# The first block's opening: scale tiles in front of shift tiles, smaller constant loads, the scaled x on VectorE

## What was changed

The tiles come in the order 8, 9, 2, 3, 0, 1. `x` is loaded on SyncE's queue after the first two tiles. Of the constants only the identity and the ones are loaded first, in two loads, and the masks later, when the projection begins. The 1,024 values of `norm1_g` come as one row; TensorE spreads them over the partitions into two PSUM banks, and VectorE multiplies `x` by them between tiles 9 and 2, and later by the scale; GpSimd no longer takes part. The biases of the shift go to PSUM ahead of time, the shift of the first half is summed after the chunks of the second, and each half's last product is now the sum of the shift.

```diff
 ADA_SUBS = KC * ADA_TILES
-ADA_FRONT = (8, 9, 2, 0, 3, 1)
+ADA_FRONT = (8, 9, 2, 3, 0, 1)
 ADA_BACK = (4, 5, 6, 7, 10, 11)
...
     if not before:
+        p.fill("n1", 2, bank=6)
         for i in ADA_SUMMED:
...
         final_g = view(scr, 4864, D)
+        squares = view(work, 2072, 2048, "p (a n) -> p a n", a=TT)
         hT_all = hT[:, :, :].rearrange("p c t -> p (c t)")
+
+        n1_row = hT_all[0:1, 2 * NBLK:2 * NBLK + D]
...
                 load(k, name, i, a["ada_w"][n])
+                if i == 1:
+                    sp.dma_start(x[:, :, :], a["x"][0].rearrange("(a p) n -> p a n", a=TT)).then_inc(S("x_in"), 16)
...
             g.drain().then_inc(S("late_zero"), 1)
-
-            k = at(firsts[0], 0)
-            g.wait_ge(S("n1_in"), 16)
-            g.wait_ge(S("x_in"), 16)
-            g.sem_inc(S("held"), 1)
-            for half in range(2):
-                c = slice(half * NBLK, (half + 1) * NBLK)
-                gain = mod[:, D:2 * D][:, c]
-                g.wait_ge(*k.emptied("ada", ADA_FRONT.index(2 + half)))
-                g.tensor_tensor(gain, gain, rowp[:, R1["n1"]:R1["n1"] + D][:, c], ALU.mult)
-                g.drain()
-                for t in range(TT):
-                    g.tensor_tensor(h[:, t, c], x[:, t, c], gain, ALU.mult).then_inc(S("front_gained"), 1)
...
-            pe.wait_ge(S("const_in"), 16)
+            pe.wait_ge(S("const_in"), 32)
             pe.wait_ge(S("cond"), 1)
...
-                def shift_sums(half, i, last):
+                def shift_sums(half, i):
                     pe.wait_ge(S("ada_acc"), i + 1)
+                    pe.drain().then_inc(k.used_sem("ada", i), 1)
                     for fb, c, b in features(half):
                         m = mm(b, front_acc(half)[:, fb * P:(fb + 1) * P],
-                               ones[:, 0:1].broadcast_to([P, T]), start=False, stop=last, skip_group_check=True)
-                        if last and c % 2:
+                               ones[:, 0:1].broadcast_to([P, T]), start=False, stop=True, skip_group_check=True)
+                        if c % 2:
                             m.then_inc(k.fill_sem("hT", c // 2), 1)
-                    pe.drain().then_inc(k.used_sem("ada", i), 1)
-
-                def gained_half(half, last):
+
+                def gained_half(half):
...
                         for fb, c, b in features(half):
-                            m = mm(b[:, t * P:(t + 1) * P], h[:, t, c * P:(c + 1) * P], diag[:, t, :], start=False,
-                                   stop=(last and t == TT - 1), skip_group_check=True)
-                            if last and t == TT - 1 and c % 2:
-                                m.then_inc(k.fill_sem("hT", c // 2), 1)
+                            mm(b[:, t * P:(t + 1) * P], h[:, t, c * P:(c + 1) * P], diag[:, t, :], start=False,
+                               stop=False, skip_group_check=True)
...
                     if i == 0:
-                        pe.wait_ge(S("mod_bias"), 32)
+                        pe.wait_ge(S("mod_bias"), 48)
                         pe.sem_inc(S("held"), 1)
-                    if c_ == 1:
-                        gained_half(0, True)
+                        for half in range(2):
+                            pe.wait_ge(*k.free("n1", half))
+                            mm(k.bank("n1", half), ones[0:1, :], n1_row[:, half * NBLK:(half + 1) * NBLK], start=True,
+                               stop=True).then_inc(k.fill_sem("n1", half), 1)
                     if c_ < 2:
-                        shift_bias(c_)
                         pe.wait_ge(*k.landed("ada", i))
...
                         if c_ == 1:
-                            gained_half(1, False)
-                        shift_sums(c_, i, c_ == 1)
+                            shift_sums(0, i - 1)
+                        gained_half(c_)
+                        if c_ == 1:
+                            shift_sums(1, i)
                         continue
...
                     pe.drain().then_inc(k.used_sem("ada", i), 1)
+                    if i < 2:
+                        shift_bias(i)
                 if l:
...
             act.dma_start(hT_all[0:1, 0:2 * NBLK], a["ada_b"][0:1, 8 * NBLK:10 * NBLK]).then_inc(S("mod_bias"), 16)
-            act.dma_start(cst[:, :], a["const1"]).then_inc(S("const_in"), 16)
-            act.dma_start(x[:, :, :], a["x"][0].rearrange("(a p) n -> p a n", a=TT)).then_inc(S("x_in"), 16)
+            act.dma_start(n1_row, a["row1"][0:1, R1["n1"]:R1["n1"] + D]).then_inc(S("mod_bias"), 16)
+            act.dma_start(ident, a["const1"][:, C_ID:C_ID + P]).then_inc(S("const_in"), 16)
+            act.dma_start(ones, a["const1"][:, C_KEEP + P:C_KEEP + 2 * P]).then_inc(S("const_in"), 16)
             act.wait_ge(S("c_in"), 16)
...
-            act.dma_start(rowp[:, 0:D], a["row1"][0:1, 0:D].broadcast_to([P, D])).then_inc(S("n1_in"), 16)
+            def masks_in():
+
+                for c0, c1 in ((C_STRICT, C_KEEP + P), (C_KEEP + 2 * P, C_END)):
+                    act.dma_start(cst[:, c0:c1], a["const1"][:, c0:c1]).then_inc(S("masks_in"), 16)
...
             for t in range(TT):
-                front_deviation(x[:, t, :], h[:, t, :], t, EPS1_COL)
+                front_deviation(x[:, t, :], squares[:, t, :], t, EPS1_COL)
             for l in range(DEPTH):
...
+                if l:
+                    exp_a()
+
+                def ahead(name, first_, n=1):
+                    parts_ahead(firsts[l], 0, name, first_, n)
+
+                upper_tokens(k, "hT", "upper1", (2, 3) if l == 0 else range(4))
                 if l == 0:
                     upper_part(part(firsts[0], 0, "xbc", 1))
-                else:
-                    exp_a()
-
-                def ahead(name, first_, n=1):
-                    parts_ahead(firsts[l], 0, name, first_, n)
-
-                upper_tokens(k, "hT", "upper1", (2, 3) if l == 0 else range(4))
-                if l == 0:
                     act.dma_start(mem[:, :, :], a["mem"][0].rearrange("(a p) n -> p a n", a=TT))\
...
                     row1_in(0, D)
+                    masks_in()
                 ahead("xbc", 0)
...
+                def front_gains(half):
+
+                    c = slice(half * NBLK, (half + 1) * NBLK)
+                    v.wait_ge(*k.emptied("ada", ADA_FRONT.index(2 + half)))
+                    for t in range(TT):
+                        v.tensor_tensor(h[:, t, c], h[:, t, c], mod[:, D:2 * D][:, c], ALU.mult)\
+                            .then_inc(S("front_gained"), 1)
+
+                def front_n1():
+
+                    v.wait_ge(S("x_in"), 16)
+                    for half in range(2):
+                        c = slice(half * NBLK, (half + 1) * NBLK)
+                        v.wait_ge(*k.filled("n1", half))
+                        for t in range(TT):
+                            m = v.tensor_tensor(h[:, t, c], k.bank("n1", half), x[:, t, c], ALU.mult)
+                        m.then_inc(k.empty_sem("n1", half), 1)
+
+                def front_diag():
+
+                    v.wait_ge(S("const_in"), 32)
+                    v.wait_ge(S("front_deviation"), TT)
+                    v.reciprocal(RS[:, 0:TT], RR[:, 0:TT])
+                    v.drain()
+                    for t in range(TT):
+                        v.tensor_scalar(diag[:, t, :], ident, RS[:, t:t + 1], None, ALU.mult)\
+                            .then_inc(S("front_diag"), 1)
+
                 for i, c_ in enumerate(ADA_FRONT if l == 0 else ()):
+                    if c_ < 2:
+                        front_gains(c_)
                     v.wait_ge(*k.landed("ada", i))
...
                     m.then_inc(S("ada_acc"), 1)
-                    if c_ == 0:
-                        v.wait_ge(S("const_in"), 16)
-                        v.wait_ge(S("front_deviation"), TT)
-                        v.reciprocal(RS[:, 0:TT], RR[:, 0:TT])
-                        v.drain()
-                        for t in range(TT):
-                            v.tensor_scalar(diag[:, t, :], ident, RS[:, t:t + 1], None, ALU.mult)\
-                                .then_inc(S("front_diag"), 1)
+                    if i == 1:
+                        front_n1()
+                    if c_ == 2:
+                        front_diag()
...
                 if l == 0:
-                    v.wait_ge(S("const_in"), 16)
                     for t in range(TT):
...
                     v.wait_ge(S("par1_in"), 16)
+                    v.wait_ge(S("masks_in"), 32)
                     v.sem_inc(S("held"), 1)
...
                     if tap > 1:
```

More of the change, by code:

```diff
@@ L1701, in late_take @@
                         take(k, "late", j, mod[:, c * NBLK:(c + 1) * NBLK])
-                if l == 0:
-                    upper_part(part(firsts[0], 0, "xbc", 1))
-                else:
+                if l:
                     exp_a()
@@ L1712, in _ @@
                 if l == 0:
+                    upper_part(part(firsts[0], 0, "xbc", 1))
```

## The computation

```python
cond = jax.nn.silu(c)                               # c is (1, 1024)
for l in range(DEPTH):
    mod = cond @ ada_w[l] + ada_b[l]                # 6 x 1024 values
    sh1, sc1, g1, sh2, sc2, g2 = [m[:, None, :] for m in jnp.split(mod, 6, axis=-1)]
    h = rms_norm(x, norm1_g[l]) * (1.0 + sc1) + sh1 # x is (1, 256, 1024)
    proj = h @ w_in[l]
    ...
```

## Where the time went without the edit

| | before |
|---|---|
| time, median of 3 | 3310.36 us |
| the profiled execution: its time, its span | 3310.11 us, 3308.3 us |
| TensorE busy over the span | 3254.7 us (98%) |
| VectorE, ScalarE, GpSimd busy | 2438.5, 1580.8, 115.2 us |
| mean granted TensorE clock | 0.996 |
| first projection product (L908) starts | 54.57 us |
| the sum of one tile on TensorE (L1160, 2 products, in step) | 1.02 us |
| one split of a PSUM bank on VectorE (L2165, 512 columns) | 0.68 us |
| bytes loaded for `cst` / `x` / `norm1_g` row on 128 partitions | 704 / 1024 / 512 KB |

### Profiler output for the unedited kernel

How to read it: one execution, slowest core, us unless ns; L and a number is a source line. 1 busy time by engine, 2 the same in 40 slices (tenths; PEclk the granted TensorE clock), 3 DMA queues, 4 the chain that set the end, 5 groups by cost and what they waited for, 6 DMA issues and landing times.

```text
span 3308.3 us, 51202 instructions
## 1 busy us (share of the span) xinstructions
PE 3254.7 (98%) x20588; PEld 2884.9 (87%) x20588; DVE 2438.5 (74%) x3555; ACT 1580.8 (48%) x1899; POOL 115.2 (3%) x38
## 2 busy tenths in 40 slices
PE   8999999999999999999999999999999999999999
PEld 6889999888889899998888888888888888888887
DVE  6879996777887769985667777666667576666675
ACT  4544554333335544554444345455554454555553
POOL 1015000000000032000000000000000000000000
PEclk9999999999999999999999999999999999999999
DMA  9454567788784245675667675544445555434453
GB/s 379 173 196 181 203 247 277 270 280 288 278 290 173 103 167 190 218 267 214 217 214 239 236 267 200 198 163 149 166 163 187 189 196 200 164 146 164 157 191 140
DMA packets 172165, 689.67 MB, mean 208 GB/s; under 512 B 12396, under 2 KB 78724, under 8 KB 99223
## 3 DMA queue, kind: packets, MB, share of 16 engines
q1 hardware_dynamic: 167492, 663.86, 55.7%
q10 hardware_dynamic: 4436, 22.53, 1.9%
HBM read 650.66 MB, written 35.68 MB: 207 GB/s over the span
## 4 chain that ended last, share of the span: by engine, by line
PE 64%; DVE 2%; ACT 1%; DVEq 1%; issue 1%; ACTq 0%
PE ps L965 12%; PE ps L1361 10%; PE ps L1016 8%; PE ps L913 7%; PE ps L971 6%; PE ps L1023 4%; PE ps L919 4%; PE ps L935 3%; PE ps L941 1%; PE ps L1322 1%; PE ps L1048 1%; PE ps L960 1%; DVE weights_lower L2152 1%; PE ps L985 1%; ACT weights_upper L1630 1%
## 5 line engine op out<-in xcount | busy, mean ns | idle before, releaser
L1630 ACT ACTIVATE weights_upper<-weights 128x2048 fp32r<-128x2048 f32 x520 | 996.5, 1917 | 1472.2 <-issue 513.5
L2152 DVE TENSOR_TENSOR weights_lower<-weights,weights_upper 128x2048 fp32r<-128x2048 f32 x498 | 1139.2, 2289 | 481.7 <-ACT weights_upper L1630 476.6
L913 PE MATMUL ps<-hT_span,weights_upper 128*128 128x256 f32 x4352 | 548.2, 284 | 0.0
L913 PEld LDWEIGHTS ps<-hT_span,weights_upper 128*128 128x128 f32 x4352 | 531.6, 192 | 5.8 <-issue 4.4
L965 PE MATMUL ps<-hT_span,weights_upper 128*128 128x512 f32 x1664 | 397.3, 391 | 0.0
L965 PEld LDWEIGHTS ps<-hT_span,weights_upper 128*128 128x128 f32 x1664 | 305.8, 188 | 59.2
L919 PE MATMUL ps<-hT_span,weights_lower 128*128 128x256 f32 x2240 | 291.7, 283 | 2.3 <-DVE weights_lower L2152 2.3
L919 PEld LDWEIGHTS ps<-hT_span,weights_lower 128*128 128x128 f32 x2240 | 278.8, 192 | 2.7 <-DVE weights_lower L2152 2.7
L1361 PE MATMUL ps<-weights_upper,hidden_lower 128*128 128x512 f32 x1008 | 250.7, 391 | 0.0
L1361 PE MATMUL ps<-weights_upper,hidden_upper 128*128 128x512 f32 x1008 | 249.0, 389 | 0.0
L1361 PE MATMUL ps<-weights_lower,hidden_upper 128*128 128x512 f32 x1008 | 248.9, 389 | 0.0
(11 more groups left out here) (440 smaller groups left out, 4128.1 us busy)
## 6 DMA issues: line engine op xcount, KB each, us to landing
weights<-in_parts SPq DMA_DIRECT2D x264, 1024.0 KB, 4.8
weights<-in_experts SPq DMA_DIRECT2D x256, 1024.0 KB, 4.9
scr<-gates SPq DMA_DIRECT2D x32, 1024.0 KB, 8.4
work<-in_ada_s SPq DMA_DIRECT2D x96, 256.0 KB, 5.3
gates<-h SPq DMA_DIRECT2D x16, 1024.0 KB, 4.8
gates<-work SPq DMA_DIRECT2D x16, 1024.0 KB, 4.8
weights<-in_ada_w SPq DMA_DIRECT2D x6, 2048.0 KB, 14.3
scr<-in_ada_l SPq DMA_DIRECT2D x35, 256.0 KB, 5.7
```

The lines of the kernel that those rows point to most:

```text
L913: m = mm(bank[:, e * T:(e + 1) * T], up[:, c, e * P:(e + 1) * P], src[1 - n][:, c, :], start=(e == 0 and n == 0 and c == 0), stop=False, s ...
L1630: f(upper[:, p_.r % SPLIT, :], raw[:, p_.r, :], ACT.Copy).then_inc(upper_ready, 1)
L2152: v.tensor_tensor(lower[:, s, :], raw[:, p_.r, :], upper[:, s, :].bitcast(F32), ALU.subtract)\
```

## Timing with the edit

The kernel needs nearly the same time, 0.24% more.

The changed kernel took 3319.42 us (median of 14 runs) against 3310.58 us for the kernel before on the same chips. The ratio is 1.0024, with a 95% interval of 1.0017 to 1.0032. One of the 14 executions took 9455.7 us; it counts in the median, which is 3319.29 us without it, and not in the ratio. The profiled execution took 3319.93 us, its span is 3318.1 us, 9.8 us more than before.

A forecast was written before the change was run, and what follows sets the result against it. Loads and VectorE were taken to bound the front until the fourth tile's sum by 33 us, then TensorE for 15.2 us; the projection at 48.7 us, 5.9 us earlier, passing nearly whole into the total, gave 3304.5 us, range 3300 to 3308.

The forecast's parts named there:

- TensorE waits for tiles: their loads, then VectorE's six steps on each: Front, until the projection's first product at 54.57 us: TensorE waits for loads and VectorE, which needs some 4.6 us per tile.
- by 33 us: Fourth tile in the front: its accumulator is ready at about 32 us, and TensorE sums it by 33 us.
- the half clock: Strongest way to a slower kernel (slower: 0.05): closing block at half speed costs 15.2 us more, ending at about 3320 us.
- the closing block: After the fourth tile's sum: TensorE's two sets of shift chunks, two transposed halves and two shift sums make 15.2 us.
- The front should pass nearly whole into the total: From the projection on TensorE is busy 98% of the time, so its 5.9 us earlier start should nearly all reach the total.

## Review

### Why the prediction was wrong

It forecast 3304.5 us, 6 us faster; the kernel took 3319.42, 9 us slower than before.

- **The step that failed** is the premise that until the projection "TensorE waits for tiles: their loads, then VectorE's six steps on each", and with it the step that TensorE sums the fourth tile "by 33 us", a microsecond after VectorE is done. Up to there the loads and VectorE went as forecast: VectorE was done at 31.88 us, where about 32 was forecast. TensorE made that sum from 44.86 to 45.9 us. It was the limit of the front from its first product to the last, and the premise was false for the kernel before too. There TensorE waited 13.55 us for the constants and after that, up to the projection at 54.57 us, only once for VectorE, 0.26 us, and never for a load (timeline of the kernel before; the idle time stands in brackets):

```profile
13.55 2.04 PE L1155 MATMUL ps<-hT,cst 1*128 1x512 f32 x2 [13.55 <-DMA cst<-in_const]
...
41.77 1.13 PE L1160 MATMUL ps<-mod,cst 128*128 128x512 f32 x2 [0.26 <-DVE mod L2188]
```

- **The late start, not seen.** The prediction counted the constants as bytes taken away (704 KB to 128 KB) and gave TensorE's start no term. TensorE cannot make its first product without the ones, and they landed at 15.45 us, 1.9 us later than before, as two small loads of 256 packets in all, beside the tiles' traffic, where the one large load was 128. Put back into one load of 704 KB they let the first product start at 13.89 us, and the kernel took 3315.63 us. With the ones written by GpSimd instead of loaded, the first product came at 8.01 us, the projection 7.26 us earlier, and the kernel took 3310.27 us.
- **The clock, put in the wrong place.** The prediction named the half clock as a risk for the closing block of 15 us, with a time of about 3320 us. That the kernel took 3319.42 us is a coincidence: the block ran at full clock, and its chunks took 3.74 and 3.65 us. The clock fell earlier, at the scale tiles, for 10.2 us in all against 3.4 us before. With the shift's single-row bias products put back directly ahead of the chunks no clock was lost there, the projection came 4.02 us earlier with the same first product, and the kernel took 3314.75 us. The Trainium skill, page "TensorE: Matmul & The Clock Gate", section "What's actually happening", says that the lower clock is the default state and that activity releases it; the trace agrees at the start, where the first tile's chunk products took 3.43 us against 1.98 us for the fourth tile's.
- **The closing block, nearly right.** Forecast at 15.7 us from the fourth tile's sum, at 33 us, to the projection, at 48.7 (its terms, 15.2 us, give full banks at 48.2 us, where 48.4 was written); it was 60.60 - 45.9 = 14.7 us.
- **The main cause** is that TensorE, the limit of the front before and after, was given a later start and more to do. Of the 6.03 us by which the projection came later (60.60 us against 54.57), 1.90 us is the later first product, and 4.13 us the longer way from there to the projection, 45.15 us against 41.02. In that way 3.4 us more of the clock were lost (5.1 against 1.7), and the two products that spread the norm row were added: with them the single-row products at the start took 3.75 us, where two had taken 2.04, and the prediction gave them no term. These two come to 5.1 us, 1.0 us more than the whole; they were not parted further. With the start and the clock mended (ones by GpSimd, and the shift's bias in VectorE's accumulators, which also spares TensorE up to 4 us of products) the projection started at 47.70 us, where 48.7 was forecast, and the kernel took 3304.63 us. TensorE then waited for VectorE, 1.08 us at the third tile and 0.89 at the fourth, as the prediction had taken it to do.
- **How much of that gain is the change's own is not shown.** No run gave the kernel before the same two repairs. An estimate from its trace says that a part is: VectorE finished its last accumulator there at 42.19 + 6.62 = 48.81 us, without a wait for TensorE, and a shift sum of 1.91 us stands behind it, so that the old order could hardly have begun the projection before 50.7 us. That 3304.63 is so near to the 3304.5 us that were forecast is in part luck, since the forecast counted neither repair.

```profile
42.19 6.62 DVE L2188 SCALAR_TENSOR_TENSOR work<-weights,stats,work 128x512 f32<-128x512 f32 x5
```

- **"The front should pass nearly whole into the total"** held in part: the 6.03 us became 7.6 us within 40 us, where VectorE waited 3.96 us instead of 2.43 for a piece of a late tile. The change thus acts behind the first projection too, for it loads the masks there. With the constants in one load ahead as before this stretch cost 0.42 us instead of 1.55, so the masks probably account for about a microsecond.

What stays open: the clock falls behind single-row products in several kernels, but with these products directly ahead of the shift's chunks it fell there when TensorE started early, at 7.54 us (the chunks took 5.42 us), and not when it started at 15.43 us (3.75 us). What exactly makes it fall was not settled. Nor was the last microsecond or two: at 991 us the two traces still stand 7.65 us apart, at the end 9.8, and the medians 8.84.

### What to carry to other kernels

Before shortening the loads and the vector work of a stage, lay out the schedule of the engine that consumes them, from its first possible instruction: an engine that starts late and never pauses again takes the whole gain away. Its waits in the trace of before tell it: here 0.26 us in 41 us. Don't judge a small load that runs beside bulk traffic by its bytes; count its rows and the loads it is split into, and don't let the first instruction of the critical engine wait for it where another engine can write the same values. Work put "ahead of time" on an engine that has no free time is not ahead of anything.

### What the runs showed of the hardware

- Beside the tiles' loads on another queue, the landing of the constants hardly went by their bytes: 128 rows of 512 bytes landed 10.2 us after issue and a second such load behind them after 12.7 us, 128 rows of 1 KB after 10.4 us, 128 rows of 5.5 KB after 11.5 us. The Trainium skill, page "DMA: Bandwidth & Descriptors", section "Queues, rings and completion order", says that each DMA engine goes round between the queues at packet granularity; the four landings, from 10.2 to 12.7 us, fit that, but no run shows the turns themselves, nor parts the number of packets from the number of loads.
- The granted clock of a window reads 1.00 for the first products too, although they took longer than the same products later (four chunk products 3.43 us at 20.83 us, 1.98 us at 43.04 us, both in the changed kernel). The durations tell of a lower clock there, the column does not.
- A TensorE that is busy in every window can still fall to half clock: 0.60 granted from 30 to 35 us with 4.74 of 5 us busy. In the changed kernel it fell right after both runs of eight products with a single row of weights (25.37 and 34.59 us); with the second run at 45.10 us in the kernel before it did not (the chunks behind took 3.75 us).
